# Full and half expert units alternated one by one, down units split ahead of the inner activations, overfull experts listed behind step one

### What does this kernel compute?

```python
def moe(h, w_router, w_gate, w_up, w_down):
    t = h.reshape(B * S, D)                                  # 256 x 1024
    top_vals, top_idx = lax.top_k((t @ w_router), 2)         # 8 experts, 2 per token
    weights = jax.nn.softmax(top_vals, axis=-1)
    gates = jnp.sum(jax.nn.one_hot(top_idx, 8) * weights[..., None], axis=1)
    for e in range(8):                                       # inner width 3584
        y = y + gates[:, e:e+1] * ((silu(t @ w_gate[e]) * (t @ w_up[e])) @ w_down[e])
```

### What does the change do?

The plan of loads and TensorE's order alternate: F0 H0 F4 H4 F5 H5 F1 H1 F2 H2 F3 H3 (F full, H half; 4 and 5 of the step before). Before it was F0 F4 F5 F1 F2 F3 H0 H1 H2 H3 H4 H5. ScalarE splits block 4 ahead of the half gate's Silu and of the rounding of the full activations. VectorE makes the list of overfull experts behind the splits of step 0 instead of ahead of the first one.

```diff
@@ expert_plan (order of the loads)
-        now, down = s < STEPS, s > 0
-        plan += [(FULL, s, 0)] * now + [(FULL, s - 1, 4), (FULL, s - 1, 5)] * down + [(FULL, s, b) for b in (1, 2, 3) if now]
-        plan += [(HALF, s, b) for b in range(4) if now] + [(HALF, s - 1, 4), (HALF, s - 1, 5)] * down
+        if s == STEPS:
+            plan += [(role, s - 1, b) for role in (FULL, HALF) for b in (4, 5)]
+            continue
+        for at, b in ((s, 0), (s - 1, 4), (s - 1, 5), (s, 1), (s, 2), (s, 3)):
+            plan += [(FULL, at, b), (HALF, at, b)] * (at >= 0)
@@ ScalarE, one step
                 if s:
+                    expert_hi(s - 1, 4)
+                    act_half_gate(s - 1)
                     round_full(s - 1)
-                    expert_hi(s - 1, 4)
                     expert_hi(s - 1, 5)
+                    if s < STEPS:
+                        expert_hi(s, 1)
+                    copy_half(s - 1)
+                else:
+                    expert_hi(s, 1)
                 if s < STEPS:
-                    for b in (1, 2, 3):
-                        expert_hi(s, b)
+                    expert_hi(s, 2)
+                    expert_hi(s, 3)
                 if s and i == 0:
                     act.wait_ge(multiplied, full_unit(s - 1, 5) + 1)
                     act.activation(y_full[:, 0:512], bank[4][:, :], ACT.Copy).then_inc(y_copied_act, 1)
+                    act.wait_ge(half_used, halves_used(s - 1, 5))
+                    act.activation(y_half[:, :], bank[6][:, :], ACT.Copy).then_inc(y_half_copied, 1)
+                if s + 1 < STEPS:
+                    expert_hi(s + 1, 0)
                 if s < STEPS:
                     act_full(s)
...
-                if s:
-                    copy_half(s - 1)
-                if s + 1 < STEPS:
-                    expert_hi(s + 1, 0)
-                if s < STEPS:
-                    act_half_gate(s)
-                if s and i == 0:
-                    act.wait_ge(half_used, halves_used(s - 1, 5))
-                    act.activation(y_half[:, :], bank[6][:, :], ACT.Copy).then_inc(y_half_copied, 1)
@@ VectorE
-            in_order(gates_sorted, gates)
-            room = const_ap("room8")
...
-            dve.tensor_copy(table[:, 0:8], listed).then_inc(table_made, 1)
+            def list_those_over():
...
             expert_lo(0, 0)
+            in_order(gates_sorted, gates)
+            dve.tensor_copy(hot, order).then_inc(sorted_made, 1)
+            dve.wait_ge(sorted_made, 1)
             for s in range(STEPS + 1):
                 if s:
+                    hid_of_half(s - 1)
                     rest_full(s - 1)
                     expert_lo(s - 1, 4)
                     expert_lo(s - 1, 5)
...
+                if s == 0:
+                    list_those_over()
                 if s and i == 0:
                     dve.wait_ge(multiplied, full_unit(s - 1, 5) + 1)
                     dve.tensor_copy(y_full[:, 512:1024], bank[5][:, :]).then_inc(y_copied_vec, 1)
+                if s + 1 < STEPS:
+                    expert_lo(s + 1, 0)
                 if s < STEPS:
                     hid_full(s)
...
-                if s + 1 < STEPS:
-                    expert_lo(s + 1, 0)
-                if s < STEPS:
-                    hid_of_half(s)
@@ TensorE, one step
                 if s:
                     turn_full(s - 1)
...
+                times_full(s, 0)
+                if s:
+                    pe.wait_ge(half_hid, s)
+                times_half(s, 0)
                 if s:
                     pe.wait_ge(full_lo, s)
+                    turn_half(s - 1)
...
                     times_full(s - 1, 4)
-                    times_full(s - 1, 5)
-                if s < STEPS:
-                    for b in (1, 2, 3):
-                        if scatters:
-                            scatter(n - 1, b - 1)
-                        times_full(s, b)
-                    if scatters:
-                        scatter(n - 1, 3)
...
-                if s:
-                    turn_half(s - 1)
-                if s < STEPS:
-                    for b in range(4):
-                        times_half(s, b)
                     pe.wait_ge(half_copied, s)
                     if n and i == 1:
                         pe.wait_ge(y_half_copied, n)
                     times_half(s - 1, 4)
+                    times_full(s - 1, 5)
                     times_half(s - 1, 5)
+                for b in (1, 2, 3):
+                    if scatters:
+                        scatter(n - 1, b - 1)
+                    times_full(s, b)
+                    if b == 3 and scatters:
+                        scatter(n - 1, 3)
+                    if b == 2:
...
+                    times_half(s, b)
```

More of the change, by code:

```diff
@@ L1127, in _ @@
                 rest_x(0, q, FINAL_BANKS[q])
-            in_order(gates_sorted, gates)
-            room = const_ap("room8")
[L1131 to L1150, removed]
-            dve.tensor_copy(table[:, 0:8], listed).then_inc(table_made, 1)
+            def list_those_over():
+                room = const_ap("room8")
+                link(dve.tensor_tensor(beyond, rank_sorted, room.unsqueeze(1).broadcast_to([P, NT, NE]), ALU.subtract))
+                link(dve.tensor_tensor(square8(above), square8(at_place), over_rows(key), ALU.mult))
+                link(dve.tensor_reduce(counts, square8(above), AX, ALU.add))
+                link(dve.scalar_tensor_tensor(out=over, in0=room, scalar=8.0, in1=const_ap("ones")[:, 0:NE], op0=ALU.mult,
+                                              op1=ALU.add))
+                link(dve.tensor_scalar(over, over, 7.5, None, ALU.add))
+                link(dve.tensor_tensor(over, counts, over, ALU.is_gt))
+                link(dve.memset(hot, 0.0))
+                link(dve.tensor_tensor_scan(upto, over, hot, 0.0, ALU.add, ALU.add))
+                link(dve.memset(listed, 0.0))
+                link(dve.tensor_copy(listed[:, 0:1], upto[:, 7:8]))
+                for j in range(3):
+                    for a, names in ((1, index), (4, order)):
+                        link(dve.scalar_tensor_tensor(out=hot, in0=upto, scalar=float(j + 1), in1=over, op0=ALU.is_equal,
+                                                      op1=ALU.mult))
+                        link(dve.tensor_tensor(hot, hot, names, ALU.mult))
+                        link(dve.tensor_reduce(listed[:, a + j:a + j + 1], hot, AX, ALU.add))
+                dve.tensor_copy(table[:, 0:8], listed).then_inc(table_made, 1)
@@ L1641, in _ @@
                 gather(0, q, FINAL_BANKS[q])
-            for s in range(STEPS + 1):
+            for s in range(STEPS):
                 n, i = s // EC, s % EC
-                scatters = n and i == 1 and s < STEPS
+                scatters = n and i == 1
                 if s:
                     turn_full(s - 1)
-                if s < STEPS:
-                    if i == 0:
-                        pe.wait_ge(x_lo, 8 * n + 8)
-                    times_full(s, 0)
+                if i == 0:
+                    pe.wait_ge(x_lo, 8 * n + 8)
+                    pe.wait_ge(x_half, 8 * n + 8)
+                times_full(s, 0)
+                if s:
+                    pe.wait_ge(half_hid, s)
+                times_half(s, 0)
                 if s:
                     pe.wait_ge(full_lo, s)
+                    turn_half(s - 1)
                     if n and i == 1:
@@ L1656, in _ @@
                     times_full(s - 1, 4)
-                    times_full(s - 1, 5)
-                if s < STEPS:
-                    for b in (1, 2, 3):
-                        if scatters:
-                            scatter(n - 1, b - 1)
-                        times_full(s, b)
-                    if scatters:
-                        scatter(n - 1, 3)
[L1665 to L1676, removed]
-                if s:
-                    turn_half(s - 1)
-                if s < STEPS:
-                    if i == 0:
-                        pe.wait_ge(x_half, 8 * n + 8)
-                    for b in range(4):
-                        times_half(s, b)
[L1684 to L1690, removed]
                     pe.wait_ge(half_copied, s)
@@ L1694, in _ @@
                     times_half(s - 1, 4)
+                    times_full(s - 1, 5)
                     times_half(s - 1, 5)
+                for b in (1, 2, 3):
[5 more added lines that the diff above has]
+                    if b == 2:
+                        if i == 2:
+                            pe.wait_ge(gate_picks_made, 4 * n + 4)
+                            if n:
+                                pe.wait_ge(x_updated, 12 + 4 * n)
+                            turn_gates()
+                        if i > 2 and n + 1 < PAIRS:
+                            if i == 3:
+                                pe.wait_ge(g_copied, n + 1)
+                            else:
+                                pe.wait_ge(x_lo, 8 * (n + 1) + 2 * (i - 3))
```

(16 more changed lines are left out.)

### Where does the old version spend its time?

One profiled execution on the slowest core, in us unless ns is written; L12 is line 12 of the kernel. 1 busy time (PEld: TensorE's weight loads), 2 busy tenths in 40 slices (PEclk: granted clock), 3 DMA queues, 4 the chain that ended last, 5 costly groups with the idle time before them and its releaser, 6 DMA issues.

```text
span 1420.5 us, 16862 instructions
## 1 busy us (share of the span) xinstructions
PE 1306.7 (92%) x6685; PEld 918.8 (65%) x6685; DVE 750.2 (53%) x726; ACT 593.3 (42%) x648; POOL 90.7 (6%) x118
## 2 busy tenths in 40 slices
PE   8899999998899699899999999999999899999995
PEld 7787999997776555566655666555556565566552
DVE  6866544547864654555544544455444554555443
ACT  5354334335353344544443434443344545243432
POOL 3501000002501100000000000000000000000000
PEclk9989999999889899999999999999999999999998
DMA  9421555553200899999997999998999999899990
GB/s 372 165 70 60 208 181 189 192 181 127 80 1 1 349 384 415 404 386 397 372 402 299 391 400 382 374 391 325 383 388 389 395 389 404 322 388 421 410 392 31
DMA packets 60361, 419.48 MB, mean 295 GB/s; under 512 B 8474, under 2 KB 8704, under 8 KB 9600
## 3 DMA queue, kind: packets, MB, share of 16 engines
q1 hardware_dynamic: 60288, 418.50, 74.0%
HBM read 417.43 MB, written 1.05 MB: 295 GB/s over the span
## 4 chain that ended last, share of the span: by engine, by line
PE 82%; DVE 8%; ACT 6%; issue 2%; POOL 1%; DMA 0%; SPq 0%; DVEq 0%; ACTq 0%; POOLq 0%
PE bank L1564 17%; PE bank L1584 14%; PE bank L1570 13%; PE bank L1294 11%; PE bank L1589 7%; DVE w_lo L1156 5%; PE bank L1280 4%; PE bank L1492 4%; ACT w_hi L700 4%; PE bank L1372 3%; PE bank L1325 2%; PE bank L1547 1%; PE bank L1599 1%; PE bank L1618 1%; PE bank L1624 1%
## 5 line engine op out<-in xcount | busy, mean ns | idle before, releaser
L1156 DVE TENSOR_TENSOR w_lo<-raw,w_hi 128x2048 fp32r<-128x2048 f32 x113 | 255.6, 2289 | 83.4 <-ACT w_hi L700 83.4
L700 ACT ACTIVATE w_hi<-raw 128x2048 fp32r<-128x2048 f32 x113 | 212.1, 1912 | 73.9 <-PE bank L1570 62.5
L1564 PE MATMUL bank<-w_hi,t_hi 128*128 128x512 f32 x448 | 180.8, 403 | 11.6 <-DVE w_lo L1156 11.6
L294 DVE TENSOR_TENSOR w_lo<-raw,w_hi 128x2048 fp32r<-128x2048 f32 x59 | 138.4, 2348 | 96.9 <-ACT w_hi L290 96.9
L1564 PE MATMUL bank<-w_hi,t_lo 128*128 128x512 f32 x448 | 177.4, 396 | 0.0
L1564 PE MATMUL bank<-w_lo,t_hi 128*128 128x512 f32 x448 | 177.3, 396 | 0.0
L1570 PE MATMUL bank<-w_hi,act_hi 128*128 128x512 f32 x224 | 98.0, 438 | 62.4 <-DVE w_lo L1156 62.4
L1156 DVE TENSOR_TENSOR w_lo<-raw_more,w_hi 128x2048 fp32r<-128x2048 f32 x55 | 124.4, 2290 | 39.3 <-ACT w_hi L700 39.3
L290 ACT ACTIVATE w_hi<-raw 128x2048 fp32r<-128x2048 f32 x59 | 112.7, 1911 | 55.5 <-PE bank L1492 31.3
L1584 PE MATMUL bank<-raw,t_half 128*64 128x512 f32 x592 | 132.7, 595 | 0.0
L1294 PE MATMUL bank<-t_hi,w_hi 128*128 128x256 f32 x416 | 118.9, 286 | 5.0 <-DVE t_lo L853 5.0
(11 more groups left out here) (253 smaller groups left out, 1973.7 us busy)
## 6 DMA issues: line engine op xcount, KB each, us to landing
raw<-in_experts SPq DMA_DIRECT2D x225, 1024.0 KB, 9.4
raw_more<-in_experts SPq DMA_DIRECT2D x111, 1024.0 KB, 9.4
raw<-in_w_in SPq DMA_DIRECT2D x18, 1024.0 KB, 5.1
raw<-in_ffn_w_gate SPq DMA_DIRECT2D x11, 1024.0 KB, 4.9
raw<-in_ffn_w_up SPq DMA_DIRECT2D x11, 1024.0 KB, 4.8
raw<-in_ffn_w_down SPq DMA_DIRECT2D x11, 1024.0 KB, 4.9
raw<-in_w_out SPq DMA_DIRECT2D x8, 1024.0 KB, 4.9
const<-in_constants SPq DMA_DIRECT2D x1, 1308.0 KB, 11.4
```

What stands on the lines that cost most here:

```text
L294: dve.tensor_tensor(w_lo[:, c % SPLIT, :], raw[:, c % RAW, :], w_hi[:, c % SPLIT, :].bitcast(F32), ALU.subtract).then_inc(lo_done, 1)
L700: act.activation(w_hi[:, c % SPLIT, :], raw_slot(m), ACT.Copy).then_inc(hi_done, 1)
L1156: dve.tensor_tensor(w_lo[:, c % SPLIT, :], raw_slot(AT[FULL, s, block]), w_hi[:, c % SPLIT, :].bitcast(F32), ALU.subtract).then_inc(lo_don ...
L1564: ins = pe.matmul(bank[i][:, :], t, w[b][:, k, i, :], start=(block == 0 and k == 0 and (a, b) == (0, 0)), stop=(block == 3 and k == 1 and ...
```

### What were the times without the change?

| | before |
|---|---|
| median of 3 runs | 1424.82 us (1423.96 to 1426.04) |
| profiled execution, own time | 1422.38 us |
| its span in the profile | 1420.5 us |
| mean granted TensorE clock | 0.965 |
| TensorE busy | 1306.7 us, 92% of the span |
| VectorE busy / ScalarE busy | 750.2 us, 53% / 593.3 us, 42% |
| expert weights loaded | 336 units of 1024.0 KB |
| HBM read | 417.43 MB, 295 GB/s over the span |
| share of the chain that ended last | PE 82%, DVE 8%, ACT 6% |

### What did the forecast say?

The prediction took the load rate, 30.2 us per step (30.9 with imperfect feeding), as the bound. Savings of 49 + 6 + 2 - 7 = 50 us from about 1424.8 gave 1375 us, range 1356 to 1398 in 8 of 10 cases.

### Did it help?

Change in run time: -2.4%.

| | before | after |
|---|---|---|
| median | 1424.4 us (4 runs) | 1391.19 us (4 runs, 1388.78 to 1391.97) |
| ratio, 95% interval | | 0.9762 [0.9745, 0.9779] |
| span of the profile | 1420.5 us | 1387.0 us |
| TensorE busy | 1306.7 us, 92% | 1334.3 us, 96% |
| mean granted clock | 0.965 | 0.980 |

The account below looks back on a forecast made before the run.

Parts of the forecast that it names:

- The wait of 2.2 us per step: TensorE idle after block 0 until block 4, rounded behind the turn, can be multiplied: 2.2 us per step, 62.4 in all.
- The reason given: Early split removes the stall; a half block's 1.7 us and the down split made ahead cover the rounding of the activations.
- Alternation would free the ring's slots evenly: In the load queue: half-expert slots come free evenly instead of in a burst, so DMA stays near 400 GB/s.
- Step time would go to the load rate: In each step: 12.58 MB at 416 GB/s, 30.2 us, sets the time, not TensorE's 28.3; 30.9 taken.
- The 1.8 us per step: Saving in each of 27 steps, from 32.7 us to 30.9: 49 us in all.
- Ten more changes of kind: On TensorE: ten more switches between matmul kinds per step may cost a guessed 0.25 us per step, 7 us back.
- The list behind step 0: At the start: VectorE's list of overfull experts, 475.22 to 481.6 before, is hidden behind step 0's splits: 6 us saved.
- Step 0 was put at about 19 us: Before the change, of 903 us from first expert matmul to last turn, about 19 are step 0, without down units.
- The chief way to a slower kernel: In the ring: nine slots too few, 4.2 us wait per step for 2.2, about 1475 us; chance of any slowdown 0.06.
- the prediction had 49 us: In the 27 steps: 1.8 us saved in each, 49 us, before the cost of added switches.
- a floor of 30.2 us under every step: In the steps: loading 12 units, 12.58 MB at 416 GB/s, takes 30.2 us, which step time goes to.
- start and end: Outside the steps: 6 us from the list hidden at the start, 2 from the down split ahead at the end.

### Why was the prediction right in direction and too large in size?

The main cause of the 33 us is a wait that went: TensorE had stood 2.1 us ahead of down block 4 in each of the 27 steps between the first and the last turn of the full activations, and 4.9 us behind the last turn, 62.4 us in all, and 3.4 us of that were left. What kept the gain so small is the alternation's own price: TensorE changes six times per step, in place of once, between the full expert's matmuls and the half expert's, at 0.34 us there and back. Over the 27 steps the terms are 27 x 2.1 = 57 us of wait gone, 11 stretches of 3.41 us at half clock gone at 1.6 us each (18 us), and 27 x 5 x 0.34 = 46 us of changes added: 29 us, and 28.3 were measured (882.9 to 854.6). The order of before with down block 4 split ahead on both engines shows the two sides apart: its 27 steps took 808.8 us, 74 less than before and 46 less than after the change.

- The wait of 2.2 us per step would go: right; in the steps it was 2.1, as the 2.2 had the 4.9 us of the end in it. The reason given, an early split and a half block that cover it together, was more than is needed, and the early split was not what did it. With the alternation alone, ScalarE's split of block 4 put back behind the rounding, the kernel took 1387.7 us and had no such wait in the 27 steps either. The early split of the change is ScalarE's alone, as VectorE's stays behind the rest of the activations; by an estimate from the timeline of before it would have left about 1.0 us of the wait in the old order. With both engines' splits moved ahead in the order of before the kernel took 1348.0 us.
- Alternation would free the ring's slots evenly and so keep the loads near 400 GB/s: the rate after was 399 GB/s between 520 and 1300 us, but this was no merit of the alternation. The old, grouped order with block 4 split ahead on both engines ran at 417 in the same stretch. So the 382 GB/s of before were not owed to slots that come free in bursts; they went up with the wait and the half clock gone.
- Step time would go to the load rate, 30.2 us, with 30.9 as the average: here the prediction failed. TensorE, not the loads, set the step: 29.87 us plain, 31.65 on average (854.6 / 27) with gathers (1.3 us and more) and the scatter steps (38.1 us), whose excess is TensorE's own work. The 1.8 us per step came out as 1.05.
- Ten more changes of kind (five there and back) were put at a guessed 0.25 us per step, 7 us in all: they cost 1.7 us per step, 46 us. This term was the mis-sized one. With four changes there and back in place of six the kernel took 1370.6 us, with ten 1444.4 us, and in the grouped order, with the list moved as in the change and block 4 split ahead on both engines, 1342.7 us. More than half of the price could have been read before: a full block alone between the scatter's matmuls took 2.98 us, in a run of three 2.79.
- The stretches at half clock were in no term. They were eleven in the 27 steps before, of 3.41 us, each about 1.6 us lost (33.4 us for a step with one, 31.8 without). In every kernel without the wait the granted clock stayed at 1.00, 2.4 GHz, through all 27 steps; with the list moved alone, where the wait stayed, there were ten such stretches. The Trainium skill (TensorE: Matmul & The Clock Gate, Part 1) has the array's default state as throttled and activity as what releases it; that agrees.
- The list behind step 0 would give 6 us: the first expert matmul came 4.7 us earlier and the first turn 2.9. Alone it gave 7.3 us by the medians and 3.4 us by the profiled spans.
- Step 0 was put at about 19 us before: from the first expert matmul (484.06) to the first turn (504.4) it took 20.3.
- The chief way to a slower kernel, nine ring slots too few for the even order and so a longer wait in each step, did not occur: TensorE waited 3.4 us ahead of the full expert's down blocks in the whole stage, and the clearest delay by loads is the first step behind the start, 32.3 us.

The misses partly cancelled, and that the time fell inside the range of 1356 to 1398 us is luck to that extent: with the price of the changes alone put right the sum would have given 1414 us, with the wait and the clock alone put right 1349. For what the steps gain, the prediction had 49 us where wait and clock gave 57 + 18 = 75, as it put a floor of 30.2 us under every step; for what they lose it had 7 where the changes took 46. So the steps came out at 28 in place of 42, and start and end at 5 in place of 8. The floor was a mistake of its own: with block 4 split ahead on both engines in the grouped order plain steps ran at 28.2 us, TensorE's own work, and the load rate showed only in the average of all steps (29.95 us, with 29.9 asked by 12.58 MB at 421 GB/s).

What part of the 0.34 us comes from the type (float32r and float32) and what from the shape (128 columns of weights for a full block, pairs of 64 for a half block) was not taken apart. The Trainium skill (TensorEngine Tiling (Array Packing), Key Properties) states that a change of tiling mode drains TensorE. The traces agree with a cost per change; that the drain is the whole of it no run here shows.

### What carries over to other kernels?

Before two kinds of matmul are interleaved to cover a wait, count the changes of kind and read their price from single blocks beside long runs of them; here one change there and back cost 0.34 us, and the wait could be removed without adding any. Look for the smallest edit that removes the wait and test it alone: one line moved on ScalarE and one on VectorE gave 77 us, the whole change 33. When two engines split a unit one after the other, moving one of them ahead can leave the other's part in the wait (here 1.0 us of 2.1, by an estimate and not by a run). A queue that looks starved may only be waiting for the engine that it feeds: a floor worked out from its rate in the kernel before belongs under the average of all steps, not under each.

### What did the runs show of the hardware?

- A change between matmuls of float32r with 128 columns of weights and float32 with 64, there and back, cost 0.33 to 0.37 us on TensorE, steadily over one, four, six and ten changes per step. The profile books it as busy time: TensorE stood at 96% and did nothing more than before.
- Stretches at half clock of 3.41 us came eleven times in 27 steps with one wait of about 2.1 us each (ten times with the list moved alone), and not once in the 27 steps of any of the six kernels without it.
- Weight units of 1024 KB on one queue of SyncE reached 421 to 422 GB/s, held over most of 800 us in the grouped order with block 4 split ahead, where the kernel before averaged 382. The Trainium skill (DMA: Bandwidth & Descriptors, Bandwidth, Measured) has 425 GB/s for 16 MB on a single core, issued from GpSimd; the trace is within 1% of it.
